# A two-layer transformer block: narrower value-projection tiles, and VectorE work moved to later stages

## The diff under test

In the value projection a chunk now holds 256 of the 512 value channels for all 1024 rows of the weights, instead of all 512 channels for 512 rows. A bank holds two token blocks by 256 channels, made in two halves, each finished within one chunk. The eviction copies two token blocks by 256 channels. On VectorE the modulation steps are spread anew: 22 in the first feed-forward layer's up projection (34 before), 22 in its down projection (as before), 8 behind the gated products `uT`, and 4 in the K projection. The K, V and Q projections take 10 taps for each chunk (9, or 8 and 9, before), 60 in all (53 before), and the attention takes 64 by a new schedule. On ScalarE the high part of the softplus of pair j+1 is made ahead of the gate copies and the weighing of pair j, not behind them.

```diff
-STEPS_DOWN = STEPS_UP + FT + 12
+STEPS_DOWN = STEPS_UP + FT
+STEPS_U = STEPS_DOWN + 22
...
-TAPS_AT = (2, 7, 4, 10, 5, 5, 7, 8, 5, 5, 7, 6)
+TAPS_AT = (4, 7, 4, 8, 7, 4, 6, 5, 7, 4, 6, 2)
...
+                if j + 1 < PAIRS:
+                    softplus_hi(j + 1)
                 if j == PAIRS - 1:
                     split_hi(C_MERGE + 1)
...
                     weigh(j)
-                if j + 1 < PAIRS:
-                    softplus_hi(j + 1)
...
                 TT_(tB[:, j, :], tA[:, j, :], tB[:, j, :], mult).then_inc(s.ffn_mul, 1)
-                ada_steps(2 if t % 2 or t == 10 else 1)
+                ada_steps(1)
...
                 TT_(uT[:, i, :], bank[U_BANKS[i]][:, :], scratch[:, i % 2, :], mult).then_inc(s.bank_free, 2)
+                ada_steps(2)
...
-                    if c0 == C_V2 and i == 0:
-                        for part in range(2):
-                            split_lo(C_V2 + part + 1)
-                            conv_taps(8 + part)
-                    elif c0 != C_V2 and n == 0:
+                    if n == 0:
                         split_lo(c + 1)
-                        conv_taps(9)
-                    dve.wait_ge(ready, done(C_V2 + 1, i, 4) if c0 == C_V2 else i + 1)
+                        ada_steps(2 if c0 == C_K2 else 0)
+                        conv_taps(10)
+                    dve.wait_ge(ready, done(c, n, 2) if c0 == C_V2 else i + 1)
...
-                        ins = V.tensor_copy(v2F[:, i, :], bank[i][:, :])
+                        at = slice(256 * (i // 2), 256 * (i // 2) + 256)
+                        ins = V.tensor_copy(v2F[:, 2 * n:2 * n + 2, at], bank[i][:, :].rearrange("p (t e) -> p t e", t=2))
...
-            for part in range(2):
-                c, slot = C_V2 + part, (C_V2 + part) % SLOTS
-                have(c)
-                for i in range(TT):
-                    if part == 0:
-                        free(B_V2 + i)
-                    for k in range(4):
-                        ts, ws = slice(P * i, P * i + P), slice(CW * k, CW * k + CW)
-                        ins = mm3(bank[i][:, :], hH[:, 4 * part + k, ts], hL[:, 4 * part + k, ts], WH[:, slot, ws],
-                                  WL[:, slot, ws], part == 0 and k == 0, part == 1 and k == 3)
...
+            for c0, free0 in ((C_K2, B_K2), (C_V2, B_V2), (C_Q2, B_Q2)):
                 for i in range(4):
                     c, n = c0 + i // 2, i % 2
                     if n == 0:
                         have(c)
                     free(free0 + i)
-                    project(bank[i][:, :], c, n, hH, hL, ALL).then_inc(s.mm_done, step(n, 2))
...
+                    if c0 == C_V2:
+                        for half in range(2):
+                            for k in range(KT):
+                                wh, wl = wblock(c, k, 0, 256)
+                                ts = slice(P * (2 * n + half), P * (2 * n + half) + P)
+                                ins = mm3(bank[i][:, 256 * half:256 * half + 256], hH[:, k, ts], hL[:, k, ts], wh,
+                                          wl, k == 0, k == KT - 1)
+                    else:
+                        ins = project(bank[i][:, :], c, n, hH, hL, ALL)
+                    ins.then_inc(s.mm_done, step(n, 2))
...
-        out[C_V2 + p] = tiles(w_in2[CW * p:CW * p + CW], [col(4, CW)]).reshape(P, CH)
+        put(C_V2 + p, w_in2, [col(8 + p, 256)])
```

More of the change, by code:

```diff
@@ L1237, in _ @@
                 TT_(tB[:, j, :], tA[:, j, :], tB[:, j, :], mult).then_inc(s.ffn_mul, 1)
-                ada_steps(2 if t % 2 or t == 10 else 1)
+                ada_steps(1)
                 dve.wait_ge(s.ffn_hi, t + 1)
                 TT_(GL[:, t, :], tB[:, j, :], GH[:, t, :], sub).then_inc(s.ffn_lo, 1)
-            assert ada_next[0] == STEPS_DOWN, ada_next
             modulation(3, 24, 32)
@@ L1244, in _ @@
             down_phase(1, C_DOWN, B_DOWN, C_U)
-            assert ada_next[0] == STEPS, ada_next
             for i in range(4):
@@ L1290, in _ @@
                     ins.then_inc(s.bank_free, 1)
+            assert ada_next[0] == STEPS, ada_next
             modulation(5, 48, 80)
@@ L1828, in _ @@
                 project(bank[U_BANKS[3] + x][:, :], C_U + 3, x, hH, hL, ALL).then_inc(s.mm_done, step(x, 2))
-            def tiles_of(c0, free0):
+            for c0, free0 in ((C_K2, B_K2), (C_V2, B_V2), (C_Q2, B_Q2)):
                 for i in range(4):
@@ L1835, in tiles_of @@
                     free(free0 + i)
-                    project(bank[i][:, :], c, n, hH, hL, ALL).then_inc(s.mm_done, step(n, 2))
-            tiles_of(C_K2, B_K2)
-            for part in range(2):
-                c, slot = C_V2 + part, (C_V2 + part) % SLOTS
-                have(c)
-                for i in range(TT):
-                    if part == 0:
-                        free(B_V2 + i)
-                    for k in range(4):
-                        ts, ws = slice(P * i, P * i + P), slice(CW * k, CW * k + CW)
-                        ins = mm3(bank[i][:, :], hH[:, 4 * part + k, ts], hL[:, 4 * part + k, ts], WH[:, slot, ws],
-                                  WL[:, slot, ws], part == 0 and k == 0, part == 1 and k == 3)
[L1849 to L1853, removed]
+                    if c0 == C_V2:
[8 more added lines that the diff above has]
+                    ins.then_inc(s.mm_done, step(n, 2))
             mod_sum(6, 4)
```

## What the kernel has to compute

```python
def hybrid_mixer(h, w_in, conv_w, conv_b, conv_ln_g, conv_ln_b, w_conv_out, w_att_out, w_o):
    proj = h @ w_in
    glu_in, qkv, gates = jnp.split(proj, [2 * CONV_WIDTH_2, 2 * CONV_WIDTH_2 + 3 * ATT_WIDTH], axis=-1)
    u_val, u_gate = jnp.split(glu_in, 2, axis=-1)
    u = u_val * jax.nn.sigmoid(u_gate)
    u = causal_depthwise_conv(u, conv_w, conv_b)              # 31 taps, 512 channels
    u = jax.nn.silu(layernorm(u, conv_ln_g, conv_ln_b))
    y_conv = u @ w_conv_out
    o = stick_breaking_attention(q, k, v)                     # 8 heads of 64, blocks of 128 queries
    y_att = o.reshape(b, s, ATT_WIDTH) @ w_att_out
    merged = jax.nn.sigmoid(g_conv) * y_conv + jax.nn.sigmoid(g_att) * y_att
    return merged @ w_o

# stick-breaking attention, per block of queries
log_keep = jnp.where(causal, log_sigmoid(-z), 0.0)            # z = scaled scores
log_after = cumsum(log_keep, reverse=True) - log_keep
a = jnp.where(causal, exp(log_sigmoid(z) + log_after), 0.0)
o = a @ v
```

## Baseline

| | |
|---|---|
| time, median of 3 runs | 1375.13 us (1371.91 to 1377.25) |
| profiled execution | 1371.91 us, span 1370.1 us |
| TensorE matmul busy | 1330.5 us (97%) |
| VectorE busy | 894.9 us (65%) |
| one matmul of 512 columns, mean busy | 389 ns in most groups |
| ScalarE busy | 527.0 us (38%) |
| chain that ended last | TensorE 90%, VectorE 5%, ScalarE 2%, DMA 1% |

### Its profile

How to read it: one execution, slowest core, us unless ns; L and a number is a source line. 1 busy time by engine, 2 the same in 40 slices (tenths; PEclk the granted TensorE clock), 3 DMA queues, 4 the chain that set the end, 5 groups by cost and what they waited for, 6 DMA issues and landing times.

```text
span 1370.1 us, 15530 instructions
## 1 busy us (share of the span) xinstructions
PE 1330.5 (97%) x6404; PEld 1080.8 (79%) x6404; DVE 894.9 (65%) x1109; ACT 527.0 (38%) x737; POOL 68.3 (5%) x131
## 2 busy tenths in 40 slices
PE   5999999989999999998999999999989999999998
PEld 2799688778888888887788777778878888888886
DVE  4778777989778777678668788756785333332224
ACT  4552444335343343222322655674333223222112
POOL 0000000000001000100000000000001120000000
PEclk8999999999999999999999999999999999999999
DMA  9424045416454555655122211122204332224331
GB/s 395 176 93 139 15 154 185 154 54 217 160 169 172 181 173 183 228 202 167 70 92 93 93 62 62 42 83 92 93 32 155 129 126 99 93 93 154 98 112 67
DMA packets 32710, 176.46 MB, mean 129 GB/s; under 512 B 4224, under 2 KB 4480, under 8 KB 17408
## 3 DMA queue, kind: packets, MB, share of 16 engines
q1 hardware_dynamic: 19296, 128.80, 26.4%
q0 software_dynamic: 13344, 46.67, 10.5%
HBM read 171.26 MB, written 4.20 MB: 128 GB/s over the span
## 4 chain that ended last, share of the span: by engine, by line
PE 90%; DVE 5%; ACT 2%; DMA 1%; issue 1%; SPq 0%; DVEq 0%; ACTq 0%
PE bank L1424 26%; PE bank L1426 26%; PE bank L1425 26%; PE bank L1734 2%; PE bank L1735 2%; PE bank L1740 2%; PE bank L1610 1%; PE bank L1934 1%; PE bank L1922 1%; PE bank L1906 1%; DMA adaf<-ada 1%; PE bank L1921 1%; DVE ada_acc L829 1%; ACT WH L355 1%; PE bank L1909 0%
## 5 line engine op out<-in xcount | busy, mean ns | idle before, releaser
L1424 PE MATMUL bank<-hH,WH 128*128 128x512 f32 x992 | 390.8, 394 | 1.9 <-DVE hL L882 1.5
L800 DVE TENSOR_TENSOR WL<-raw,WH 128x2048 fp32r<-128x2048 f32 (+1 forms) x104 | 236.8, 2278 | 236.9 <-ACT WH L355 236.7
L1426 PE MATMUL bank<-hH,WL 128*128 128x512 f32 x992 | 387.1, 390 | 0.0
L1425 PE MATMUL bank<-hL,WH 128*128 128x512 f32 x992 | 386.9, 390 | 0.0
L355 ACT ACTIVATE WH<-raw 128x2048 fp32r<-128x2048 f32 (+1 forms) x107 | 203.4, 1904 | 245.1 <-DMA raw<-weights 245.0
L1424 PEld LDWEIGHTS bank<-hH,WH 128*128 128x128 f32 x992 | 186.6, 188 | 45.0 <-DVE hL L882 4.1
L1426 PEld LDWEIGHTS bank<-hH,WL 128*128 128x128 f32 x992 | 186.6, 188 | 39.3
L1425 PEld LDWEIGHTS bank<-hL,WH 128*128 128x128 f32 x992 | 186.8, 188 | 37.6 <-issue 0.2
L829 DVE SCALAR_TENSOR_TENSOR ada_acc<-ada_half,csil,ada_acc 128x1024 f32<-128x1024 f32 x70 | 89.6, 1281 | 7.0 <-DMA ada_half<-ada_later 4.0
L1270 DVE SCALAR_TENSOR_TENSOR cacc<-uT,vec,cacc 128x511 f32<-128x511 f32 (+29 forms) x120 | 79.9, 728 | 0.0
L328 POOL DMA_DIRECT2D ada_half<-ada_later x80 | 42.7, 534 | 585.2 <-DVE ada_acc L829 320.1
(11 more groups left out here) (321 smaller groups left out, 2053.0 us busy)
## 6 DMA issues: line engine op xcount, KB each, us to landing
raw<-weights SPq DMA_DIRECT2D x108, 1024.0 KB, 5.0
ada_half<-ada_later POOLq DMA_DIRECT2D x80, 512.0 KB, 4.1
adaf<-ada SPq DMA_DIRECT2D x8, 1024.0 KB, 17.4
xT<-x_t SPq DMA_DIRECT2D x2, 1024.0 KB, 6.2
x_rows<-xB POOLq DMA_DIRECT2D x32, 64.0 KB, 2.2
x_tok<-x_rows POOLq DMA_DIRECT2D x1, 2048.0 KB, 10.0
out_t<-x_tok SPq DMA_DIRECT2D x8, 256.0 KB, 2.0
ctxT<-ctx_t SPq DMA_DIRECT2D x1, 1024.0 KB, 27.9
```

The costliest lines, as they stand in the source:

```text
L800: TT_(WL[:, slot, 0:width], raw[:, slot, 0:width], WH[:, slot, 0:width], sub).then_inc(s.lo_done, 1)
L1424: mm(o, lh, rh, start=start, stop=False, skip_group_check=skip)
L1425: mm(o, lh, rl, start=False, stop=False, skip_group_check=skip)
L1426: return mm(o, ll, rh, start=False, stop=stop, skip_group_check=skip)
```

## A guess before measuring

TensorE was taken to set the pace, with VectorE's moved work costing only where it overran its slack. Terms of +1.2, +0.7 and +0.8 us summed to +2.7 us, giving 1377.8 us, range 1372.5 to 1384.0 us.

## Measured

New time over old: 1.0069, so slower.

The changed kernel takes 1385.31 us against 1376.93 us (medians of 7 runs each): a ratio of 1.0069, 95% interval 1.0045 to 1.0095. The medians differ by 8.4 us; the ratio makes it about 9.5 us slower, and the text goes by the ratio.

What follows compares the result with a forecast made beforehand.

Steps and rivals of the forecast that it cites:

- ScalarE's order: At the attention's start, ScalarE's reordered copy waits on a late VectorE before weighing the first scores: an estimated +0.8 us.
- The value tiles: In the value projection, 192 matmuls of 256 columns replace 96 of 512, 23.0 us against 21.8 us: +1.2 us.
- VectorE between K and Q: Between the K and Q projections, VectorE gets about 12 us more work against 10.5 us idle: about +0.7 us.
- The bank that was named as the bottleneck: VectorE's last Q eviction ends near 770 us, while the second score group needs its bank at 768.04 us: about +0.7 us.
- The strongest way to be slower: In the attention, ScalarE's copy delays value matmuls in most of sixteen iterations, about 0.7 us each, giving 1388 us.
- The steps taken out of the first up projection: In the first feed-forward layer, removing these steps frees no TensorE time, since TensorE was not waiting there.

## Afterwards

### Why the prediction was wrong

The kernel became 0.69% slower (0.45 to 0.95%), about 9.5 us, where 2.7 us and a range up to 1384.0 us had been forecast. The main cause by the traces is VectorE: the modulation steps that were moved behind the gated products and into the K projection had to wait for their loads, and VectorE was late with the low parts of weight chunks that TensorE needed. The loss lies between the K projection and the end of the attention, 9.8 us in the profiled executions: 4.9 us from these steps, 3.6 us from ScalarE's new order, 1.3 us from the 256-column value tiles. With the modulation steps alone put back where they were, the time from ScalarE's last copy of K to its first copy of Q fell from 33.4 to 28.5 us, against 27.2 us in the kernel before. With ScalarE's order alone put back, the times from the scores to the first value matmuls and from there to the last ones were those of the kernel before. With both put back 1.3 us were left. The traces, one execution of each kernel, rank the steps first; the timed ratios with the steps or the order put back (1.0041 and 1.0025) have overlapping intervals and do not rank the two, and their medians lean the other way.

**The value tiles, forecast at 1.2 us: right.** Their matmuls start 0.120 us apart against 0.227 us for twice the columns, and with steps and order both put back the time from K to Q was 1.3 us longer than before. The Trainium skill, "TensorE: Matmul & The Clock Gate", section "Back-to-back issue gap", gives columns divided by 2.4 GHz plus 2.5 ns for isolated matmuls at full clock, and says that this undercounts at few columns and overcounts at many; by it the tiles would cost an estimated 0.24 us. At 256 columns the trace agrees with that warning (120 ns against 109 ns by the formula); at 512 it does not (227 ns against 216 ns, more and not less). The measured distances decide: they are 13 ns more than columns by 2.4 GHz at either width (120 against 107 ns, 227 against 213 ns), so that halving the width pays them twice.

**VectorE between K and Q, forecast at 0.7 us: the step that failed.** It set 12 us of added work against 10.5 us of idle time over the whole stretch, and asked only whether the last eviction of Q would be late for the second group of score matmuls. Three things were wrong with that. Slack was added up over the stretch, while each weight chunk has a deadline of its own: TensorE was ready for the second value chunk 3.3 us before VectorE had its low part. The eight steps behind the gated products were left out; one group of steps ends there, with a transpose and a reduction (1.25 and 1.22 us). And the steps were priced at their busy time, though each needs a load into one of two buffers, and that load starts only when VectorE has finished with the buffer. It then took 4.5 to 6.5 us to land. Spread through the first feed-forward layer of the kernel before, one or two steps for each 10.9 us of TensorE's work in the up projection, the loads were done in time but for one wait of 0.75 us; closer together they were not. VectorE waited 6.6 us for them. With the same VectorE work and the loads begun ahead into seven more buffers, TensorE waited for no low part at all and the loss from K to Q fell from 6.2 to 1.4 us. The bank that was named as the bottleneck cost nothing: the second score group followed the first after 0.85 us, before as after. The estimate that this eviction would end near 770 us does not follow from the sum either: 12 us against 10.5 us puts its end near 767 us, ahead of the score group at 768.04 us, so that the 0.7 us rested on no row.

**ScalarE's order, forecast at 0.8 us: the direction was right, the term too small and the reason wrong.** ScalarE now copies the high part of the next pair's softplus before it weighs the present one, and waits for VectorE's sum if that is not there yet. This cost 3.6 us in three waits of TensorE (2.2, 0.8 and 0.7 us), at the first value matmuls and at two later ones, not only the first one that was counted; no row stood behind the 0.8 us. At the first, ScalarE waited 2.2 us for VectorE's sum; at the later two it waited 0.26 us and not at all, and the copy of 1.0 and 1.2 us was what came ahead of the weighing. The prediction put the cost down to a late VectorE, and that was wrong: with the modulation steps put back and VectorE in time the three waits were the same to a tenth, and in the kernel before, with nothing but the new order, they came to 3.0 us. The new order of the taps made the first wait longer (2.2 against 0.9 us) by standing ahead of VectorE's sum. The strongest way to be slower that the prediction named, waits in most of the sixteen iterations and 1388 us, was this order too; it struck in three iterations only. Two of them are the only ones where TensorE has no gate matmul between the softplus sums and the values; of the fourteen with twelve such matmuls only the first waited.

**The steps taken out of the first up projection free nothing: right.** From the first matmul of the first feed-forward layer to that of the gated projections it took 370.2 us in both profiles.

### What to carry to other kernels

Work that moves onto an engine with idle time has to be held against the next deadline of each buffer that this engine hands on, not against idle time added up over a stage. A step that reads a streamed buffer costs its load as well as its busy time once it stands closer to its neighbours than a load takes; moving VectorE's modulation steps back to the first up projection took 4.9 us away here, giving their loads more buffers 4.8 us. On an in-order engine, what frees the next consumer goes ahead of what prepares the one after: a copy for the next pair, and the wait for VectorE ahead of it, cost TensorE 3.6 us here although ScalarE and VectorE had idle time. Where twelve other matmuls stood between the softplus sums and the values, the copy was hidden in every iteration but the first.

### What the runs showed of the hardware

The granted TensorE clock can fall after a short wait, and then the wait costs more than its length. The granted clock is the figure behind POOL's busy time, for the stretch that the row begins with; first the kernel with ScalarE's order put back, then the changed kernel:

```profile
740.00:744.00 4.00, 3.37 (x17) 3.37 (x18) 4.00 (x7) 1.91 (x1) 0.00 (x0) 0.62 0.35 145
744.00:748.00 4.00, 4.00 (x34) 4.00 (x34) 4.00 (x7) 0.00 (x0) 0.00 (x0) 0.95 0.00 0
...
736.00:740.00 4.00, 3.07 (x25) 3.07 (x26) 4.00 (x6) 1.26 (x1) 0.00 (x0) 1.00 0.42 178
740.00:744.00 4.00, 4.00 (x36) 4.00 (x35) 4.00 (x8) 0.65 (x1) 0.00 (x0) 1.00 0.00 0
```

In both no matmul had started for 3.6 us, because VectorE's low part of the second value chunk was late. In the first the clock was 0.62 over the next 4 us, matmuls of 256 columns started 0.213 us apart instead of 0.120 us until about 744.4 us, and the time from ScalarE's last copy of K to its first of Q was 1.2 us longer; in the second the clock stayed at 1.00. In the kernel before with the modulation steps alone moved, after 4.37 us between two starts, the clock was 0.50 for the next 4 us (1.2 of 2.4 GHz), 512 columns took 0.427 us, and some 3 us were lost on top of the wait (7.2 us longer from K to Q than in the kernel before, for a gap of 4.37 us, of which 0.23 us is the usual distance). The Trainium skill's section "Back-to-back issue gap" of "TensorE: Matmul & The Clock Gate" gives columns divided by 1.2 GHz for the throttled array, 213 and 427 ns; these two traces agree.
